# Order of the loads, folds and last sums at the seam of a hybrid trunk's two spectral stages

### What is the reference?

```python
def long_conv_bidir(u, h_fwd, h_bwd):
    length = u.shape[1]
    kern = jnp.concatenate([h_fwd, jnp.zeros_like(h_fwd[:1]), jnp.flip(h_bwd[1:], 0)], 0)
    u_f = jnp.fft.rfft(u.astype(jnp.float32), n=2 * length, axis=1)
    k_f = jnp.fft.rfft(kern, n=2 * length, axis=0)
    return jnp.fft.irfft(u_f * k_f[None], n=2 * length, axis=1)[:, :length]

def hyena_mix(z, conv_w, conv_b, h_fwd, h_bwd, d_skip):
    z = dwconv_centred(z, conv_w, conv_b)
    x0, x1, v = jnp.split(z, 3, axis=-1)
    w = x1 * v
    y = long_conv_bidir(w, h_fwd, h_bwd).astype(w.dtype) + d_skip * w
    return x0 * y

def merge_branches(ya, yb, yc, a_gate, b_gate, c_gate, g_a, g_b, g_c, w_branch_out, w_out):
    m = (jax.nn.sigmoid(g_a) * ((ya * jax.nn.silu(a_gate)) @ w_branch_out[0])
         + jax.nn.sigmoid(g_b) * ((yb * jax.nn.silu(b_gate)) @ w_branch_out[1])
         + jax.nn.sigmoid(g_c) * ((yc * jax.nn.silu(c_gate)) @ w_branch_out[2]))
    return m @ w_out
```

### What does the change do?

The last two turned blocks are stored after the first two token blocks are loaded, instead of before, and VectorE waits for these stores before it writes further. The count of tiles that GpSimd awaits before its first two folds is taken in the first stage, as `LAST_TILES`. The low halves of branch tiles 0, 2 (GpSimd) and 1, 3 (VectorE) are made between the steps of the last two token blocks instead of behind them. Of the last token block, VectorE makes the imaginary products first and does the imaginary sum itself, where GpSimd did it in two additions.

```diff
--- before.py
+++ after.py
@@ -1261,6 +1261,7 @@
                 v.tensor_tensor(agate[:, t, :], agate[:, t, :], th[:, of], ALU.mult).then_inc(ya_done, 1)
 
             LAST_TURNS = (2 * NCH - 2, 2 * NCH - 1)
+            LAST_TILES = first_tile(2 * NCH - 1)
             block = stages.enter_context(nc.Block())
             @block.sync
             def _(sp_):
@@ -1336,12 +1337,12 @@
                         sp_.wait_ge(ul_done, KD)
                         c = slice(half * SLOTS // 2, (half + 1) * SLOTS // 2)
                         sp_.dma_start(lw[:, c, :, :], a["lru_gate"][t_, :, c]).then_inc(lw_land, 16)
-                    if what == "turn":
-                        if n == LAST_TURNS[0]:
-
-                            for i in range(4, 8):
-                                sp_.wait_ge(lag_fold, 2 * (i // 2 - 1))
-                                load_lags(sp_, i)
+                    if what == "turn" and n == LAST_TURNS[0]:
+
+                        for i in range(4, 8):
+                            sp_.wait_ge(lag_fold, 2 * (i // 2 - 1))
+                            load_lags(sp_, i)
+                    if what == "turn" and n not in LAST_TURNS:
                         store_w(n)
                     if what == "root" and n == (NB - 1, 1):
 
@@ -1699,6 +1700,10 @@
                     sp_.wait_ge(conv_done, TILES)
                     blocks(0)
                     blocks(1)
+                    for n in LAST_TURNS:
+                        for dst, src, done in ((wh_dram, wsh, wsh_done), (wl_dram, wsl, wsl_done)):
+                            sp_.wait_ge(done, n + 1)
+                            sp_.dma_start(dst[n], src[:, n % 2, :]).then_inc(w_out[n % 2], 16)
                     sp_.dma_start(itab, a["idft"]).then_inc(tab_land, 16)
                     for what, n in ORDER:
                         if what == "filter":
@@ -1723,7 +1728,7 @@
                 def _(pool):
                     g = nc.gpsimd
                     st = pool_steps.on(pool)
-                    pool.wait_ge(all_mm, first_tile(2 * NCH - 1))
+                    pool.wait_ge(all_mm, LAST_TILES)
                     fold(pool, g, 0)
                     fold(pool, g, 1)
                     pool.wait_ge(all_mm, TILES)
@@ -1733,13 +1738,16 @@
                     fold(pool, g, 3)
                     for j in range(NCORES):
                         p = prods[j % 2]
+                        if j == NCORES - 2:
+                            low_branch(pool, g, 0, wl_pool)
                         if 0 < j < NCORES - 1:
                             pool.wait_ge(minus_done, j)
                             pool.wait_ge(yr_done, j)
                             g.tensor_tensor(yr, yr, p[0], ALU.add).then_inc(yr_done, 1)
+                        if j == NCORES - 2:
+                            low_branch(pool, g, 2, wl_pool)
                         if j == NCORES - 1:
-                            for e in range(0, EARLY, 2):
-                                low_branch(pool, g, e, wl_pool)
+                            continue
                         pool.wait_ge(prod_done, NPR * j + 4)
                         if j == 0:
                             g.tensor_tensor(yi, p[2], p[3], ALU.add).then_inc(yi_done, 1)
@@ -1845,6 +1853,8 @@
                     turned_low(dve, LAST_TURNS[1])
                     scan(dve, NB - 1, 1)
                     dve.wait_ge(ya_done, NB)
+                    for s in range(2):
+                        dve.wait_ge(w_out[s], 32 * NCH)
                     dve.wait_ge(lag_fold, 8)
                     for what, g in ORDER:
                         if what == "filter":
@@ -1854,6 +1864,8 @@
                                                 ALU.subtract).then_inc(tabl_done, 1)
                         else:
                             j = g
+                            if j == NCORES - 1:
+                                low_branch(dve, v, 1, wl_dv)
                             dve.wait_ge(hw_mm, j + 1)
                             dve.wait_ge(spec_copy, NM * (j + 1))
 
@@ -1861,24 +1873,33 @@
                             after(dve, yi_done, j - 1)
                             p, f = prods[j % 2], spec[j % HR]
                             real, imag = pw[:, 0:2, :], pw[:, 2:4, :]
-                            v.tensor_tensor(p[0], real, f[:, REAL, :], ALU.mult).then_inc(prod_done, 1)
-                            v.tensor_tensor(p[1], imag, f[:, IMAG, :], ALU.mult).then_inc(prod_done, 1)
-                            v.tensor_tensor(p[2], real, f[:, IMAG, :], ALU.mult).then_inc(prod_done, 1)
-                            v.tensor_tensor(p[3], imag, f[:, REAL, :], ALU.mult).then_inc(prod_done, 1)
-                            dve.wait_ge(prod_done, NPR * j + 2)
+                            if j < NCORES - 1:
+                                v.tensor_tensor(p[0], real, f[:, REAL, :], ALU.mult).then_inc(prod_done, 1)
+                                v.tensor_tensor(p[1], imag, f[:, IMAG, :], ALU.mult).then_inc(prod_done, 1)
+                                v.tensor_tensor(p[2], real, f[:, IMAG, :], ALU.mult).then_inc(prod_done, 1)
+                                v.tensor_tensor(p[3], imag, f[:, REAL, :], ALU.mult).then_inc(prod_done, 1)
+                                dve.wait_ge(prod_done, NPR * j + 2)
                             if j == 0:
                                 v.tensor_tensor(yr, p[0], p[1], ALU.subtract).then_inc(yr_done, 1)
-                            else:
+                            elif j < NCORES - 1:
                                 v.tensor_tensor(p[0], p[0], p[1], ALU.subtract).then_inc(minus_done, 1)
                             if j + 4 < NLAG:
                                 fold(dve, v, j + 4)
 
-                    j = NCORES - 1
-                    dve.wait_ge(minus_done, NCORES - 1)
+                    j, p, f = NCORES - 1, prods[(NCORES - 1) % 2], spec[(NCORES - 1) % HR]
+                    v.tensor_tensor(p[2], real, f[:, IMAG, :], ALU.mult).then_inc(prod_done, 1)
+                    v.tensor_tensor(p[3], imag, f[:, REAL, :], ALU.mult).then_inc(prod_done, 1)
+                    v.tensor_tensor(p[0], real, f[:, REAL, :], ALU.mult).then_inc(prod_done, 1)
+                    v.tensor_tensor(p[1], imag, f[:, IMAG, :], ALU.mult).then_inc(prod_done, 1)
+                    dve.wait_ge(prod_done, NPR * j + 2)
+                    st(v.tensor_tensor(p[2], p[2], p[3], ALU.add))
+                    low_branch(dve, v, 3, wl_dv)
+                    dve.wait_ge(yi_done, j)
+                    v.tensor_tensor(yi, yi, p[2], ALU.add).then_inc(yi_done, 1)
+                    dve.wait_ge(prod_done, NPR * j + 4)
+                    st(v.tensor_tensor(p[0], p[0], p[1], ALU.subtract))
                     dve.wait_ge(yr_done, j)
                     v.tensor_tensor(yr, yr, p[0], ALU.add).then_inc(sum_done, 1)
-                    for e in range(1, EARLY, 2):
-                        low_branch(dve, v, e, wl_dv)
                     for i, k in enumerate((2, 3, 0, 1)):
                         dve.wait_ge(sh_done, i + 1)
                         v.tensor_tensor(y_low[:, k, :], y[:, k, :], y_high[:, k, :].bitcast(F32), ALU.subtract).then_inc(sl_done, 1)
```

### What did one profiled run look like?

The page is one execution under the profiler, slowest core; times in us unless marked ns, Lnnn a source line. Parts: engine busy times, 40 slices in busy tenths (PEclk is TensorE's granted clock), DMA queues, the critical chain, the costliest instruction groups (busy, mean ns, idle before and its releaser), DMA issues. The chain is left out here.

```text
span 1021.9 us, 15708 instructions; the slowest of 8 cores (999.6 to 1021.9 us)
## 1 busy us (share of the span) xinstructions
PE 888.6 (87%) x5732; PEld 757.9 (74%) x5732; DVE 618.3 (60%) x1116; ACT 526.4 (52%) x1035; POOL 403.1 (39%) x299
## 2 busy tenths in 40 slices
PE   4586989969889999969998989989899888986795
PEld 1136988858778888969898889988898854545684
DVE  4744881784563633344466169386693757987586
ACT  5533872742654647443454783855937622213551
POOL 0344321223261433553444251422413152887682
PEclk9756888889999999979999899999999998987898
DMA  8955652644563745558855141351330326750561
GB/s 257 342 190 183 194 193 72 191 139 145 152 212 105 224 153 181 178 179 282 276 146 173 45 136 49 92 167 33 134 104 32 124 89 246 233 188 1 176 242 42
DMA packets 89450, 161.01 MB, mean 158 GB/s; under 512 B 9496, under 2 KB 53338, under 8 KB 88221
## 3 DMA queue, kind: packets, MB, share of 16 engines
q1 hardware_dynamic: 87646, 154.24, 47.3%
q0 software_dynamic: 1728, 5.77, 1.4%
HBM read 127.47 MB, written 32.51 MB: 157 GB/s over the span
## 5 line engine op out<-in xcount | busy, mean ns | idle before, releaser
L164 PE MATMUL pb<-uh,wh 128*128 128x260 f32 x768 | 227.4, 296 | 8.4 <-POOL ul L1362 6.4
L165 PE MATMUL pb<-ul,wh 128*128 128x260 f32 x768 | 221.8, 289 | 0.0
L166 PE MATMUL pb<-uh,wl 128*128 128x260 f32 x768 | 221.6, 289 | 0.0
L164 PE MATMUL pp<-uh,wh 128*128 128x256 f32 (+2 forms) x544 | 181.1, 333 | 14.8 <-DVE wl L946 12.6
L165 PE MATMUL pp<-ul,wh 128*128 128x256 f32 (+2 forms) x544 | 175.5, 323 | 0.0
L166 PE MATMUL pp<-uh,wl 128*128 128x256 f32 (+2 forms) x544 | 175.3, 322 | 0.0
L1362 POOL TENSOR_TENSOR ul<-ur,uh 128x260 fp32r<-128x260 f32 x120 | 91.6, 786 | 198.3 <-DVE uh L1503 100.5
L164 PEld LDWEIGHTS pb<-uh,wh 128*128 128x128 f32 x768 | 149.6, 195 | 13.1 <-DVE wl L1497 8.7
L165 PEld LDWEIGHTS pb<-ul,wh 128*128 128x128 f32 x768 | 150.0, 195 | 0.6 <-issue 0.2
L166 PEld LDWEIGHTS pb<-uh,wl 128*128 128x128 f32 x768 | 149.8, 195 | 0.0
L763 POOL TENSOR_TENSOR wl<-wide,wh 128x1024 fp32r<-128x1024 f32 x28 | 67.1, 2396 | 183.4 <-ACT wh L856 183.4
(11 more groups left out here) (272 smaller groups left out, 1757.3 us busy)
## 6 DMA issues: line engine op xcount, KB each, us to landing
wide<-in_w_in SPq DMA_DIRECT2D x58, 512.0 KB, 5.1
ur<-u_dram SPq DMA_DIRECT2D x60, 260.0 KB, 3.3
wm<-in_w_mod SPq DMA_DIRECT2D x8, 1024.0 KB, 10.8
wide<-in_x SPq DMA_DIRECT2D x16, 512.0 KB, 5.0
u_dram<-tok SPq DMA_DIRECT2D x32, 256.0 KB, 3.0
bm<-in_bias SPq DMA_DIRECT2D x8, 768.0 KB, 5.7
wide<-in_near SPq DMA_DIRECT2D x10, 512.0 KB, 6.9
wide<-in_lru_gate SPq DMA_DIRECT2D x8, 640.0 KB, 5.4
```

The source lines that it names most:

```text
L164: pe.matmul(bank, wh, xh, start=first, stop=False)
L165: pe.matmul(bank, wh, xl, start=False, stop=False)
L166: return pe.matmul(bank, wl, xh, start=False, stop=last)
```

### How fast was the old version?

| | before |
|---|---|
| time, median of 3 runs | 1022.84 us (1014.96 to 1030.16) |
| profiled execution's own time | 1023.72 us |
| its span, slowest core (core 5) | 1021.9 us (999.6 to 1021.9 over the cores) |
| granted TensorE clock, core 5 | 0.911 |
| busy share: TensorE, VectorE, ScalarE, GpSimd | 87%, 60%, 52%, 39% |

### What happened to the run time?

Faster: a run takes 0.72% less time than it did.

The changed kernel takes 1014.79 us (median of 17 runs), the kernel before 1024.79 us (median of 17). The ratio is 0.9928 with a 95% interval of 0.9903 to 0.9952, which is 7.4 us less, give or take 2.5: faster, by less than 2%.

The account below looks back on a forecast made before the run. TensorE's waits at the seam and the finish were taken as on the path to the end; 6 plus 5.5 us, less some for the tail, made about 11 and 1012 us, 8 times in 10 between 1002 and 1020.

Parts of the forecast that it names:

- TensorE starves at the seam: Between first stage and token blocks: TensorE's waits of 2.35 and 5.16 us close, first token transform 8 us sooner.
- The clock held too: At the seam: with both waits closed, TensorE should hold its clock, which was 0.81 there; no separate time given.
- VectorE has its scans to finish first: At the seam: scans start some 3 us sooner, so VectorE's first product comes 6 to 7 us sooner.
- The token blocks: Stretch behind the first product: VectorE, busy all of 870 to 900, passes the gain on, less about 1 us.
- The seam was priced at 6 us: The passage into the token blocks: its share of the forecast gain, 6 us.
- The finish: At the end: imaginary sum ready by about 934, additions 1.2 us each, inverse 5 to 6 us sooner; 5.5 in the sum.
- The tail: Kernel's end: transfers took 0.79 of the DMA engines, so some gain is lost, from 11.5 to about 11 us.
- The sum, 11 us and a time of 1012: Whole kernel: 6 plus 5.5, or 11.5 us, less some for the tail, about 11; time 1012 us.
- The way to the other side: Rival: folds and halves slow VectorE, store wait delays first product, tail waits as before; 1027 us, no separate chance given.

Follow-up runs that it names:

- the second trace of the kernel before: The kernel before, unchanged, run once more with a trace on another chip than the first four experiments; measured 1029.31 us.

### Why was the prediction right in the time and wrong in one term?

The main cause of the gain is the order of the transfers at the seam, where the first stage passes into the second. The first token blocks no longer wait behind the last turned stores, so TensorE transforms the first one 11.9 us behind the last projected tile instead of 20.5, and VectorE's first product comes at 20.0 us instead of 25.8. With the seam's edits alone (the late stores and the early folds) the time is 0.9924 of before (0.9882 to 0.9966), the same as with the full change (0.9928); with the stores put back in front, and all else changed, it is 0.9996 (0.9972 to 1.002).

Point by point:

- *TensorE starves at the seam, and its first token transform will come 8 us sooner.* Right: 8.6 us. Its waits of 2.35 us for the folds and 5.16 us for the first token blocks are gone, and so is VectorE's of 3.40 us. The clock held too: over the 25 us from ScalarE's last read of a projected tile on, its mean was 0.98 to 1.00 on every core, and 0.81 to 0.86 before.
- *VectorE has its scans to finish first, so its first product gains only 6 to 7 us.* Right, slightly high: 5.8 us. The last scan starts 2.9 us sooner (11.5 us behind that read of the last tile instead of 14.4), and on core 3 of the changed kernel the last of the scans' work ends at 837.17 (836.75 plus 0.42) and the first product starts at 837.21.
- *The token blocks, where VectorE was busy throughout, pass on what the first product gains, less 1 us.* This took the wrong engine for most traces. VectorE is the busier one at a clock of 1.00. At 0.81 it is TensorE: in the second trace of the kernel before it was busy 10.00 of 10 us at 870 to 880, VectorE 8.95. From TensorE's first token transform to the end of the last product it takes 81.4 us in the first trace of the kernel before (clock mostly 1.00) and 85.7 to 86.7 in the traces of the changed kernel, its five partly undone forms and the kernel before on another chip, where 0.81 is frequent (medians; the finish's half tile, below, is 1.5 of it at most). And with only the stores put back the first product came 0.4 us later than with only the folds put back, the first token transform 3.6 later, and the last product's end 3.8 later. So what is passed on there is the transform's gain of 8.6 us and not the product's 5.8. This is read from traces; in no run was the clock held. The seam was priced at 6 us, and its edits measured 7.8 (1 minus 0.9924 of 1021.58; the interval allows 3.5 to 12).
- *The finish, that is the half tiles made early and the last imaginary sum on VectorE, gains another 5.5 us: the imaginary sum is ready sooner, the inverse starts sooner, and the branch products no longer stand in its way.* This is the step that failed. With the finish alone the time was 0.999 of before (0.9946 to 1.0034): 1.0 us won, with an interval from 5.5 us won to 3.5 us lost, so the time alone does not settle the size and the traces do. The sum itself came as forecast: its high half starts 4.4 us behind the last product instead of 10.6, or 6.2 sooner, though the addition of the products took 2.1 to 2.6 us where 1.2 was priced. Three things took most of it back.
  1. The half tile that VectorE now makes ahead of the last products waits 1.83 us for ScalarE and then takes 2.21 us. On the cores at 0.81 the last block's products start 9.7 us behind those of the block before; with the halves put back behind them it was 8.2. That is 1.5 us. The two cores at 1.00 pay it elsewhere: their distance is 7.8, but the second half tile takes 2.71 us instead of 0.69, and the high half comes 6.0 us behind the last product.
  2. From the high half to the inverse it takes 3.1 us instead of 1.5: VectorE does the real part of the sum (1.22 and 1.22 us) before the low half that the inverse needs. That is 1.6 us.
  3. From the inverse's start to the end of its products it takes 8.4 us instead of 6.4 (medians). The branch products were what TensorE used to do right up to the inverse; now it idles 4.26 us for a half tile and 1.23 us before the inverse, and runs the inverse at a lower clock: on core 1 the granted clock was 0.50 at 920 to 925 and 0.70 at 925 to 930. With the halves put back, the inverse came straight behind the branch products, that core stood at 1.00, and it took 6.4 us again. That is 2.0 us. The branch products had not stood in the inverse's way before, either: it started 1.5 us behind the high half.

  6.2 less 1.5, 1.6 and 2.0 leaves 1.1 us. As a cross-check on one chip, from the first token transform to the end of the inverse's products it is 104.0 us with the seam's edits alone, and 101.9 to 102.4 us in the three kernels that have the finish (alone, with the folds put back, with the stores put back): 1.6 to 2.1 us less. So the finish is worth 1 to 2 us where 5.5 were forecast.
- *The tail may give some back.* It doesn't: from the inverse's end to the end of the kernel it is 70.1 to 71.7 us in all eight traces (medians).
- *The sum, 11 us and a time of 1012.* The time was 1014.79 and the gain 7.4 us: the place of the seam's gain was right, and the finish was over-priced by about 4 us. That the time came so close has some luck in it: by the measured 7.8 us the seam was priced too low by about 2, which made up for part of the finish.
- *The way to the other side, that folds and halves slow VectorE and the gain is lost.* One piece of it is real, the half ahead of the last products, at 1.5 us. The wait for the stores cost nothing that a row shows. With the early folds put back, the time was the full change's within its interval (0.9889 to 0.9952 of before), although the first product came 2.8 us later: of the seam's two parts the order of the stores is the one that pays.

A first suspicion was that the change itself brought on the clock of 0.81 that six cores show in its trace. The kernel before shows the same 0.81 on all eight cores when traced on another chip, with its pauses in place, and so does the kernel with the finish alone. So the change is not needed for it. On the chip where the parts were run singly, the mean clock over all cores was 0.925 both for the kernel before and with the seam's edits alone; for the first chip this is not shown.

### What carries over to other kernels?

Put the load that the next stage's first matmul needs ahead of stores that nobody awaits yet: here taking that order back cost 7 of 1022 us, all else kept. When a sum is moved off a chain, follow all that the consumer needs, in its engine's own order: the inverse also needed a low half from an engine that now had more to do, and stood behind matmuls that waited for a half tile. An idle stretch right before a burst of matmuls is paid for again in the clock: the inverse took 8.4 us behind waits of 4.26 and 1.23 us, and 6.4 without them. And before a gain at one engine's first step is carried through a stage, see which engine is busy without a break there: here it was VectorE at one clock and TensorE at the other.

### What did the hardware show unexpectedly?

The granted clock has a level of 0.81 that it holds for tens of microseconds while TensorE is busy without a break: in the trace after on six cores through the token blocks (core 3: 860 to 880 and on), in the second trace of before on all eight. It is not a mix of 1.2 and 2.4 GHz: on core 1 after, successive matmuls of 512 columns within a token transform start 0.26 to 0.27 us apart, one like the other, where core 4 of the same trace, at 1.00, has 0.22 to 0.24, and the low clock gave 0.42 to 0.43 (core 1 of the first trace of before, between 880 and 890). First core 1, then core 4:

```profile
898.37 0.43 PE L165 MATMUL pw<-w_low,tabh 128*128 128x512 f32 x1
898.63 0.43 PE L166 MATMUL pw<-w_high,tabl 128*128 128x512 f32 x1
898.89 0.43 PE L164 MATMUL pw<-w_high,tabh 128*128 128x512 f32 x1
```

```profile
866.72 0.39 PE L165 MATMUL pw<-w_low,tabh 128*128 128x512 f32 x1
866.95 0.40 PE L166 MATMUL pw<-w_high,tabl 128*128 128x512 f32 x1
867.18 0.40 PE L164 MATMUL pw<-w_high,tabh 128*128 128x512 f32 x1
```

It came and went with chip and execution for the same program; in before's first trace the token blocks had next to none of it.

The Trainium skill, page "TensorE: Matmul & The Clock Gate", Part 1, describes a peak-current limit that takes a whole die to 13/16 of its clock and holds it there while the load lasts. The level agrees with these traces (0.81), and so does the holding in the trace after and the second of before; in the first of before all eight cores ran the same load mostly at 1.00. The whole die doesn't agree: in the trace after, cores 4 and 5 ran nearly all token blocks at 1.00 while cores 6 and 7 of the same die stood at 0.81.
